# One list of attention steps, with scores issued two steps ahead of the value matmuls

### What does this kernel compute?

```python
def attend(q_blk):
    sc = jnp.einsum('bqhd,bkhd->bhqk', q_blk, k).astype(jnp.float32) * scale
    p = jax.nn.softmax(sc, axis=-1).astype(v.dtype)
    return jnp.einsum('bhqk,bkhd->bqhd', p, v)
```

### What does the change do?

The loops over heads, query halves and key blocks become one list of 256 steps a sequence. The first two steps' scores are issued ahead of the loop. In each step TensorE now gets the scores of the step after the next one, and then the value matmuls of this step, and this goes on over the ends of blocks. Matmuls, exps, tiles and banks are the same in number and size, and the bank pair of a step's scores goes by its number in the list.

```diff
-            it = 0
-            for h in range(8):
-                for qh in range(2):
-                    obk = 4 + 2 * (it % 2)
-                    q0 = qh * 1024
-
-                    def s_mm(kb, sb0):
-                        for t in range(2):
-                            mm(psb(sb0 + t), KT[0:96, h, kb * 128:(kb + 1) * 128],
-                               QT[0:96, h, q0 + t * 512:q0 + (t + 1) * 512], True, True)
-                    s_mm(0, 0)
-                    for kb in range(NB):
-                        sb0 = 2 * (kb % 2)
-                        if kb + 1 < NB:
-                            s_mm(kb + 1, 2 * ((kb + 1) % 2))
-                        pt = PT[kb % 3]
-                        act(pt.rearrange("p (a b) -> p a b", a=2), PS[:, sb0:sb0 + 2, :], AF.Exp)
-                        for t in range(2):
-                            mm(psb(obk + t), VA[:, kb * 8 + h, :], pt[:, t * 512:(t + 1) * 512], kb == 0, kb == NB - 1)
...
+            steps = [(h, qh, kb) for h in range(8) for qh in range(2) for kb in range(NB)]
+
+            def s_mm(n):
+                h, qh, kb = steps[n]
+                for t in range(2):
+                    mm(psb(2 * (n % 2) + t), KT[0:96, h, kb * 128:(kb + 1) * 128],
+                       QT[0:96, h, qh * 1024 + t * 512:qh * 1024 + (t + 1) * 512], True, True)
+
+            s_mm(0)
+            s_mm(1)
+            for n, (h, qh, kb) in enumerate(steps):
+                obk = 4 + 2 * ((n // NB) % 2)
+                q0 = qh * 1024
+                pt = PT[n % 3]
+                act(pt.rearrange("p (a b) -> p a b", a=2), PS[:, 2 * (n % 2):2 * (n % 2) + 2, :], AF.Exp)
+                if n + 2 < len(steps):
+                    s_mm(n + 2)
+                for t in range(2):
+                    mm(psb(obk + t), VA[:, kb * 8 + h, :], pt[:, t * 512:(t + 1) * 512], kb == 0, kb == NB - 1)
+                if kb == NB - 1:
...
```

More of the change, by code:

```diff
@@ L799, in build_program @@
                        ob[0:64, :, :], rden[0:64, :].rearrange("p (a b) -> p a b", a=2), ALU.mult)
-                    it += 1
             for nm in ("PT0", "PT1", "PT2", "rden", "QT", "KT", "VA"):
```

### Where does the old version spend its time?

One profiled execution on the slowest core, in us unless ns is written; L12 is line 12 of the kernel. 1 busy time (PEld: TensorE's weight loads), 2 busy tenths in 40 slices (PEclk: granted clock), 3 DMA queues, 4 the chain that ended last, 5 costly groups with the idle time before them and its releaser, 6 DMA issues.

```text
span 2691.1 us, 27100 instructions; the slowest of 8 cores (2673.4 to 2691.1 us)
## 1 busy us (share of the span) xinstructions
PE 1949.6 (72%) x9056; PEld 814.6 (30%) x9056; DVE 1454.0 (54%) x1347; ACT 1357.5 (50%) x1578; POOL 280.7 (10%) x468
## 2 busy tenths in 40 slices
PE   4732378888567888879957323888875688888897
PEld 2410132222233333334434101222222233333343
DVE  2568744343464777742335687434344656777423
ACT  4668578888133333321155795787872333333211
POOL 1101210000401111110011112000013011111000
PEclk9875699999798999989978656999997899999899
DMA  6400000000247333363343000000003563333332
GB/s 163 81 0 4 20 1 8 8 1 1 73 155 94 34 34 32 32 100 113 110 138 68 2 12 10 1 16 1 1 1 92 154 79 33 35 36 32 82 110 102
DMA packets 128567, 139.11 MB, mean 52 GB/s; under 512 B 95792, under 2 KB 96304, under 8 KB 128304
## 3 DMA queue, kind: packets, MB, share of 16 engines
q0 software_dynamic: 103616, 47.07, 14.6%
q1 hardware_dynamic: 24816, 90.31, 10.6%
HBM read 148.76 MB, written 33.55 MB: 68 GB/s over the span
## 4 chain that ended last, share of the span: by engine, by line
PE 36%; ACT 24%; DVE 18%; issue 12%; DMA 6%; POOL 2%; SPq 0%; ACTq 0%; DVEq 0%; POOLq 0%
PE ps L426 34%; ACT sb L394 22%; DVE sb L408 14%; DMA sb<-out 3%; POOL sb L397 2%; PE ps L429 2%; DVE sb L397 2%; ACT L394 1%; DMA sb<-x 1%; ACT sb L412 1%; DVE sb L436 1%; DMA sb<-w_up 1%; DMA sb<-w_down 1%; DVE sb L432 1%; SPq L374 0%
## 5 line engine op out<-in xcount | busy, mean ns | idle before, releaser
L426 PE MATMUL ps<-sb 128*128 128x512 bf16 (+3 forms) x8160 | 1878.0, 381 | 508.2 <-ACT sb L394 275.9
L426 PEld LDWEIGHTS ps<-sb 128*128 128x128 bf16 (+1 forms) x8160 | 752.7, 99 | 1606.7 <-issue 894.2
L394 ACT ACTIVATE sb<-sb 128x1024 f32<-128x1024 f32 (+9 forms) x424 | 373.9, 891 | 720.8 <-DVE sb L408 373.5
L408 DVE SCALAR_TENSOR_TENSOR sb<-ps,sb 128x2047 f32<-128x2047 f32 (+1 forms) x304 | 506.5, 1674 | 238.9 <-ACT sb L394 219.5
L394 ACT ACTIVATE sb<-ps 128x1024 bf16<-128x1024 f32 (+1 forms) x544 | 516.7, 996 | 124.3 <-PE ps L426 123.9
L423 DVE RECIPROCAL sb<-ps 64x1024 f32<-64x1024 f32 x32 | 209.9, 6559 | 384.8 <-PE ps L426 384.8
L394 ACT ACTIVATE sb<-ps,sb 128x2048 f32<-128x2048 f32 (+1 forms) x152 | 246.3, 1655 | 168.6 <-PE ps L426 168.4
L397 POOL TENSOR_TENSOR sb<-sb 128x512 bf16<-128x512 bf16 (+4 forms) x272 | 157.1, 601 | 1225.0 <-PE ps L426 696.7
L408 DVE SCALAR_TENSOR_TENSOR sb<-sb 128x1024 bf16<-128x1024 f32 (+3 forms) x224 | 256.3, 1176 | 11.8 <-DVE sb L423 0.9
L429 PE MATMUL ps<-sb 128*128 128x128 bf16 (+1 forms) x896 | 80.8, 244 | 219.2 <-DVE sb L408 108.1
L397 DVE TENSOR_TENSOR sb<-ps,sb 128x128 f32<-128x128 f32 (+2 forms) x256 | 127.7, 551 | 203.9 <-DMA sb<-out 126.8
(11 more groups left out here) (18 smaller groups left out, 149.7 us busy)
## 6 DMA issues: line engine op xcount, KB each, us to landing
sb<-x SPq DMA_DIRECT2D x64, 512.0 KB, 5.3
out<-sb SPq DMA_DIRECT2D x64, 512.0 KB, 3.3
sb<-w_up POOLq DMA_DIRECT2D x88, 256.0 KB, 4.4
sb<-out SPq DMA_DIRECT2D x32, 512.0 KB, 4.3
sb<-w_down POOLq DMA_DIRECT2D x44, 256.0 KB, 10.1
sb<-w_in POOLq DMA_DIRECT2D x16, 360.0 KB, 18.7
sb<-w_o POOLq DMA_DIRECT2D x16, 256.0 KB, 22.0
sb<-cst SPq DMA_DIRECT2D x6, 512.0 KB, 4.5
```

What stands on the lines that cost most here:

```text
L394: P.add("act", lambda e: e.activation(out=o, in_=i, func=func, **kw), reads=rd, writes=wr)
L408: P.add("dve", lambda e: e.scalar_tensor_tensor(out=o, in0=a, scalar=s, in1=b, op0=op0, op1=op1), reads=rd, writes=[o])
L426: P.add("pe", lambda e: e.matmul(o, l, r, start=start, stop=stop), reads=[l, r], writes=[o])
```

### How fast was the old version?

| what | value |
|---|---|
| time, median of 3 executions | 2696.42 us (2693.64 to 2696.48) |
| the profiled execution, span of its slowest core | 2691.1 us |
| PE (TensorE) busy | 1949.6 us, 72% |
| ACT (ScalarE) busy | 1357.5 us, 50% |
| DVE (VectorE) busy | 1454.0 us, 54% |
| ACT exps of the form 128x1024 from PSUM | 516.7 us busy, 124.3 us idle just before them |
| stretch 470 to 540 us, in attention: PE and ACT busy, of 70 us | 56.67 and 56.17 us |
| granted TensorE clock in that stretch, as a share of full | 1.00 |

### Faster or slower?

Run time went down by 5.1%.

The changed kernel takes 2559.08 us (2557.97 at the fastest) against 2696.45 us of before in the same comparison: ratio 0.9487, 95% interval 0.9474 to 0.9501, so 137 us less. Its median is of six executions, two of them slower at a lower granted clock on one die (2594.78 and 2631.24 us), and the ratio is taken from the other four.

A forecast was written before the change was run, and what follows sets the result against it. The prediction took the loop between ScalarE and TensorE as attention's limit: 16 steps of 0.935 us make a block 15.0 us, 4.3 less, 137 us over 32 blocks, so 2560 us, between 2546 and 2582.

The forecast's parts named there:

- ScalarE and TensorE wait for each other through the score banks: Attention stage: neither engine is full, the loop between them is the limit; two steps take 2.29 us before the change.
- A step becomes 0.935 us: Attention stage after the change: two matmuls instead of four between exps in the same banks, 1.87 us for two steps.
- the loop through the banks at 0.935: Attention, exp to next exp in its banks: 0.14 + 0.61 + 0.09 + 1.03 us, 1.87 for two steps.
- ScalarE at 0.92: Attention: ScalarE's own need a step, a pair of exps of 1.94 us less its last exp of 1.03.
- TensorE at 0.86: Attention: TensorE's own need a step, four matmuls of 0.215 us at the dense rate.
- Exps may not overlap in a long run, 0.97 us a step: Attention, fallback case: without overlap of exps a block takes 15.5 us and the gain is 119 us.
- The granted clock might fall with TensorE busy over nine tenths of the stage beside a full ScalarE: Attention, case for slower: 1.72 us a step, some 265 us more, about 2960 us; chance of slower 0.02.
- A block saves 4.3 us, 32 blocks 137 us, the time becomes 2560 us: Attention: a block of 16 steps falls from 19.24 to 15.0 us; over 32 blocks this gives the forecast time.
- that ScalarE alone sets the changed kernel's step: Expectation for halved score matmul columns: ScalarE sets the 0.928 us step, so same time within 5 us, 2554 to 2564 us.

### Why was the prediction right?

The main cause of the measured gain is the order of TensorE's instructions within a step. With the order changed and the restart at each block's end kept, the kernel took 2602.88 us against 2698.35 of the kernel before: 95 of the 137 us that the whole change gives. With the one list alone, values still ahead of scores, it took 2668.43 us, 30 us less. The rest comes from the two together, since a restart costs 0.92 us a block beside the old order and 1.35 us beside the new one.

The steps of the prediction, one by one:

- *ScalarE and TensorE wait for each other through the score banks.* Right. Before, an exp's two banks were filled again only after two value matmuls and two score matmuls, and the pair of steps took 2.29 us. With only the list of steps, so that nothing restarts, the pairs still took 2.29 us; with the scores first and the restart kept, the wait between pairs was gone. The two engines still wait for each other after the change, in a shorter loop.
- *A step becomes 0.935 us.* It is 0.928. The prediction took the largest of three limits close together: the loop through the banks at 0.935, ScalarE at 0.92 (the two rows that it named give 1.94 - 1.03 = 0.91), TensorE at 0.86. All three sizes were right within 0.01 us, and so was their order. The loop (an exp frees two banks, two matmuls fill them with new scores, the next exp reads those) was added up as 0.14 us from an exp's end to the scores, 0.61 for two matmuls, 0.09 until ScalarE starts and 1.03 for the exp, 1.87 us for two steps; the trace has 0.14, 0.59, 0.11 and 1.02 us, 1.86 in all. ScalarE's own pace is 0.917 us a step: with half of the score columns the loop was shorter, the steps fell no further than that, and each exp lasted 1.21 us, where it lasts 1.02 in the changed kernel as in the kernel before. TensorE's is 0.867 us, with half of the exp columns, where ScalarE waits in each step and TensorE never does. So the loop is the limit that counts, 0.011 us over ScalarE's pace and 0.061 over TensorE's. The busy times hide that: ScalarE is busy without a gap and TensorE for over 99% of the stage, but exps overlap, matmuls have modelled ends, and neither engine is full.
- *Exps may not overlap in a long run, 0.97 us a step.* This lower bound of the gain did not come about. Each exp lasts 1.02 us, and the next starts 0.92 to 0.94 us after it. The Trainium skill, ScalarE: Activation LUTs, in the section What ACT_TABLE_LOAD costs, gives 0.833 ns an element and 186 ns fixed for an activation with immediate scale and bias (these exps are given neither), and an overlap of about 93 ns between activations that follow each other; estimated from that page, a step of 1024 would be 186 + 853 - 93 = 946 ns. The trace agrees on the first figure, (1021 - 597) / 512 = 0.828 ns an element by the exps of 1024 and of 512, and measures 917 ns a step where ScalarE is full, 3% less than the page's figures give.
- *The granted clock might fall with TensorE busy over nine tenths of the stage beside a full ScalarE.* It didn't: 1.00, the 2.4 GHz level, in both windows of 220 us of attention.
- *A block saves 4.3 us, 32 blocks 137 us, the time becomes 2560 us.* A block saves 19.24 - 14.86 = 4.38 us, 140 us by that rate and 139.1 us by the stages' ends on one core. The span of that core fell by 135.7 us: the stages without a change took 3.4 us more in that execution. So that 2559.08 us lies within 1 us of the forecast is luck in part: two small errors cancel, a step forecast 0.007 us too long and the extra time of the other stages.

One expectation set behind the prediction missed: that ScalarE alone sets the changed kernel's step, so that half of the score columns would change nothing beyond 5 us. They made it 7 us faster (2551.84 us), because the loop sets the step, as the prediction had it. The gain ends there because ScalarE's own pace is only 0.011 us a step below.

### What carries over to other kernels?

Where a producer and a consumer pass two buffers back and forth, lay out the loop in time: from the consumer's end to its next start in the same buffer. Whatever stands between in the producer's program order is on the path, though it belongs there only by habit; put the work that frees the loop first, and let work that nobody waits for yet fill the time behind it. Then compare the new loop with each engine's own time, worked out from rows that show it unhindered, since the largest of the three is what the stage took here; and look at the restarts of the loop, which cost more once nothing else waits.

### What did the runs show of the hardware beyond that?

- Exps that read PSUM ran as fast beside a busier TensorE: 1021 ns each before and after (means in the window of 470 to 540 us on core 0, where TensorE's busy time rose from 56.67 to 69.66 of 70 us), and the reciprocal that reads PSUM stayed at 6.56 us.
- The idle time shown ahead of an instruction is no measure of what a wait costs: with the one list and the old order, the exps' idle time per pair was 0.21 us where it had been 0.35, and the pair took the same 2.29 us. In the middle of the changed kernel's attention no idle time is shown at all, and the loop through the banks still sets the step. Only starts of the same instruction, one round apart, show the period.
- Nor is an instruction's duration its engine's pace: with half of the score columns each exp lasted 1210 ns instead of 1021, for the same work, and they followed each other every 917 ns.
